# Two layers of a hybrid recurrent decoder: one gate product in another PSUM ring, output evictions of VectorE reordered

## The edit

The product z goes to a bank of Q and not of P, from the second block on; its place in Q's order is behind aG3 (the last attention product of the GLA heads) and ahead of U0, U1 and UG (the updates of the states). ScalarE's waits for it follow. On VectorE out00 and out01 are evicted ahead of the first part of the states' update (`dve_states1`), out10 between the two parts, and out11 ahead of the scan `dve_hscan`. Ahead of the change out00 and out01 came between the two parts, out10 behind the scan `dve_gscan`, and out11 behind `dve_hscan`.

```diff
+        def RZ(b):
+            return P if b == 0 else Q
...
             if inb:
-                P.plan("z", b)
+                RZ(b).plan("z", b)
...
             if b > 0:
-                act.wait_ge(*P.filled("z", b - 1))
+                act.wait_ge(*RZ(b - 1).filled("z", b - 1))
...
-            act.wait_ge(*P.filled("z", b))
-            ps = P.bank("z", b)
+            act.wait_ge(*RZ(b).filled("z", b))
+            ps = RZ(b).bank("z", b)
...
-            ins.then_inc(P.done("z", b), 1)
-            act.wait_ge(*P.emptied("z", b))
+            ins.then_inc(RZ(b).done("z", b), 1)
+            act.wait_ge(*RZ(b).emptied("z", b))
...
-            if ina:
-                dve_states1(a)
             if ino:
                 dve_out(o, 0, 0)
                 dve_out(o, 0, 1)
+            if ina:
+                dve_states1(a)
+            if ino:
+                dve_out(o, 1, 0)
             if ina:
                 dve_states2(a)
...
             if ino:
-                dve_out(o, 1, 0)
+                dve_out(o, 1, 1)
             if inb:
                 dve_hscan(b)
...
-            if ino:
-                dve_out(o, 1, 1)
...
-                pe.wait_ge(*P.before("z", b))
+                pe.wait_ge(*RZ(b).before("z", b))
                 for u in range(2):
-                    ins = mm(P.bank("z", b)[:, u * 256:(u + 1) * 256], w2b[:, b // 8, u * 128:(u + 1) * 128], rbT[:, :], True, True)
-                ins.then_inc(P.full, 1)
+                    ins = mm(RZ(b).bank("z", b)[:, u * 256:(u + 1) * 256], w2b[:, b // 8, u * 128:(u + 1) * 128], rbT[:, :], True, True)
+                ins.then_inc(RZ(b).full, 1)
```

More of the change, by code:

```diff
@@ L2158, in build @@
                 dve_s_fin()
+            if ino:
+                dve_out(o, 0, 0)
+                dve_out(o, 0, 1)
             if ina:
@@ L2161, in build @@
             if ino:
-                dve_out(o, 0, 0)
-                dve_out(o, 0, 1)
+                dve_out(o, 1, 0)
             if ina:
```

## What the kernel has to compute

```python
h = rmsnorm(x, norm_g)
p = einsum('btd,de->bte', h, w_in)
qa, fa, ia, za, qb, kb, vb, zb, rb, uc, zc = split(p)
# HGRN2 group: gated recurrence, 6 heads of 64x64
o_a = head_rmsnorm(gated_recurrence(silu(qa), k_a, ia, log_f, s_hg), ...) * silu(za)
# GLA group: the gates come from a rank-16 product
log_g = log_sigmoid(rb @ gla_w2 + gla_b2) / GLA_TAU
o_b = head_rmsnorm(gated_recurrence(qb * B_DK**-0.5, kb, vb, log_g, s_gla), ...) * silu(zb)
# S5 group: diagonal SSM, gelu, GLU
y_c = gelu(s5_ssm(uc, ...)); y_c = y_c * sigmoid(y_c @ w_glu + b_glu)
o_c = y_c * silu(zc)
out = einsum('bte,ed->btd', concat([o_a, o_b, o_c]), w_out)
return x + out, states
```

## The kernel as it stood

| | before |
|---|---|
| time, median of 3 runs | 933.74 us (928.53 to 958.31) |
| the profiled execution's own time | 927.08 us |
| its span, slowest core | 925.8 us |
| PE busy | 784.1 us (85%) |
| DVE busy | 589.8 us (64%) |
| ACT busy | 491.1 us (53%) |
| POOL busy | 277.5 us (30%) |
| granted TensorE clock, median of the dies | 0.901 and 0.900 |
| chain that ended last, by engine | PE 59%, DVE 18%, issue 9%, ACT 6% |

### Profiler output for the unedited kernel

How to read it: one execution, slowest core, us unless ns; L and a number is a source line. 1 busy time by engine, 2 the same in 40 slices (tenths; PEclk the granted TensorE clock), 3 DMA queues, 4 the chain that set the end, 5 groups by cost and what they waited for, 6 DMA issues and landing times.

```text
span 925.8 us, 23899 instructions; the slowest of 8 cores (915.8 to 925.8 us)
## 1 busy us (share of the span) xinstructions
PE 784.1 (85%) x8246; PEld 524.4 (57%) x8246; DVE 589.8 (64%) x1157; ACT 491.1 (53%) x927; POOL 277.5 (30%) x383
## 2 busy tenths in 40 slices
PE   0576598989989898998989898989989898989774
PEld 0454365765747565574757575765847465665531
DVE  5876736647474754668475656747676765666655
ACT  3383655636355555445555565737366555645443
POOL 7301212222213354453212222222214444541320
PEclk9887779999888988797999999999989989798787
DMA  8994363736245345439662562231314344250302
GB/s 186 188 210 106 49 121 92 127 83 131 85 61 149 110 128 124 145 101 203 223 178 70 170 159 68 93 84 47 113 33 121 102 144 117 70 157 17 106 13 101
DMA packets 112804, 106.14 MB, mean 115 GB/s; under 512 B 78400, under 2 KB 87504, under 8 KB 112288
## 3 DMA queue, kind: packets, MB, share of 16 engines
q1 hardware_dynamic: 98944, 67.41, 24.7%
q0 software_dynamic: 11728, 33.28, 19.7%
q10 hardware_dynamic: 2016, 3.93, 1.2%
HBM read 91.82 MB, written 34.02 MB: 136 GB/s over the span
## 4 chain that ended last, share of the span: by engine, by line
PE 59%; DVE 18%; issue 9%; ACT 6%; DMA 3%; POOL 2%; SPq 1%; DVEq 1%; ACTq 0%; POOLq 0%
PE P_bank L380 40%; PE Q_bank L380 17%; DVE xo L1530 3%; DVE wout L782 2%; DVE S L1450 2%; ACT L2045 2%; PE P_bank L432 1%; ACT gu L1254 1%; DVE S L1456 1%; DMA gF<-scr_g 1%; SPq L1135 1%; DMA scr_g<-g 1%; DVE attG L1413 1%; DVE gb L1444 1%; ACT ga L1241 1%
## 5 line engine op out<-in xcount | busy, mean ns | idle before, releaser
L380 PE MATMUL P_bank<-hT,win 128*128 128x256 bf16 x2432 | 296.5, 279 | 15.4 <-DVE xo L1530 13.6
L380 PEld LDWEIGHTS P_bank<-hT,win 128*128 128x128 bf16 x2432 | 235.2, 100 | 58.1 <-issue 19.6
L380 PE MATMUL P_bank<-wout,mixT 128*128 128x512 bf16 x512 | 134.5, 411 | 46.3 <-ACT gu L1254 32.8
L380 PEld LDWEIGHTS P_bank<-wout,mixT 128*128 128x128 bf16 x512 | 49.2, 103 | 115.6 <-issue 74.6
L380 PE MATMUL P_bank<-win,hT 128*128 128x512 bf16 (+1 forms) x512 | 109.1, 368 | 1.0 <-ACT vtok L1353 1.0
L1711 POOL TENSOR_TENSOR rs<-rs,sz 128x512 f32<-128x512 f32 x48 | 61.1, 1272 | 92.6 <-ACT rs L1340 87.1
L1396 DVE TENSOR_TENSOR hT<-P_bank,pp 128x1024 bf16<-128x1024 bf16 x32 | 39.2, 1225 | 71.1 <-PE P_bank L432 71.1
L380 PEld LDWEIGHTS P_bank<-win,hT 128*128 128x128 bf16 x512 | 52.2, 106 | 41.7 <-issue 20.7
L1656 POOL CAST SbH<-S 128x192 bf16<-128x192 f32 x48 | 17.6, 366 | 171.4 <-DVE S L1456 171.4
L1618 DVE SCALAR_TENSOR_TENSOR mixT<-Q_bank,pp,rs 128x256 bf16<-128x256 f32 x96 | 41.8, 476 | 38.0 <-POOL rs L1711 37.9
L1685 POOL TENSOR_TENSOR zz<-zz,ga 128x512 f32<-128x512 f32 x16 | 18.8, 1177 | 128.8 <-DVE ga L1572 128.7
(11 more groups left out here) (300 smaller groups left out, 1551.9 us busy)
## 6 DMA issues: line engine op xcount, KB each, us to landing
xt<-xp SPq DMA_DIRECT2D x16, 512.0 KB, 7.7
xo<-xp SPq DMA_DIRECT2D x16, 512.0 KB, 5.3
y<-xo SPq DMA_DIRECT2D x16, 512.0 KB, 4.7
xt<-y SPq DMA_DIRECT2D x16, 512.0 KB, 3.8
win<-w_in POOLq DMA_DIRECT2D x14, 512.0 KB, 13.1
xo<-y SPq DMA_DIRECT2D x14, 512.0 KB, 4.9
yp<-xo SPq DMA_DIRECT2D x14, 512.0 KB, 2.8
wout<-w_out POOLq DMA_DIRECT2D x8, 512.0 KB, 12.5
```

Of the source, the lines that this page charges most:

```text
L380: return pe.matmul(out, lhsT=lhsT, rhs=rhs, start=start, stop=stop, skip_group_check=True)
```

## A guess before measuring

TensorE was taken to set the pace mid-iteration, stopped by buffers, not data. The bank's 27 us and the evictions' 16 us made 43 at most; less 12 left 31 off an undisturbed 930: 900 us, 80% range 886 to 917.

## On the chip

Change in run time: -3.5%.

| | before | after |
|---|---|---|
| time, median | 931.13 us (4 runs, 928.09 to 958.31) | 899.03 us (4 runs, 892.56 to 900.38) |
| ratio of the two | | 0.9652, 95% interval 0.9581 to 0.9723 |
| the profiled execution's own time | 927.08 us | 898.62 us |
| its span, slowest core | 925.8 us (core 3) | 897.4 us (core 6) |
| PE busy | 784.1 us (85%) | 772.2 us (86%) |

In some executions, of the kernel before as of its variants, the cores of one die show a lower granted clock and the time is 1.4% to 7.2% longer (958.31 us is one of them); every ratio of this document, and every range of times given beside one, leaves them out.

A forecast was written before the change was run, and what follows sets the result against it.

The forecast's parts named there:

- out01 takes the bank of z and waits until ScalarE has read z: TensorE's output projection, mid-iteration: z in Q removes this wait, about 1.9 us an iteration, 14 times, 27 us.
- The reordered evictions should take away most of the 20.3 us ... I count 16 us: TensorE's 26 waits for VectorE's output evictions: out00, out01 leave once filled, out10 behind 2.5 us of state updates; 16 us.
- I expect some back ... I take off 12 us: Deduction of 12 us from 43 us at most: ScalarE moves forward less than TensorE, and its exponentials come late.
- The first reason given: Second layer: ScalarE idled only 1.00 us before evicting v0, so it advances less than TensorE; the sums hang on it.
- VectorE's HGRN2 scan, now behind the eviction of out11, makes ScalarE's exponentials late: Other reason for the 12 us deduction: the scan behind out11 moves ScalarE's exponentials late; no separate size given.
- The states ... ready when the o products begin: Before the o products: states end some 1.3 us later against TensorE, yet are still ready in time.
- The strongest way to the other side: Late state updates and scans make TensorE wait at o products and sums, plus lower clock: 925 us; within 2%, chance 0.17.

## Looking back

### Why the prediction was right, and which of its terms were not

The prediction was 900 us, some 31 us under 930; measured were 899.03 us, ratio 0.9652. The main cause of the gain is that z, the product of the GLA gates, no longer sits in the ring of three PSUM banks: a piece of the output (out01) had waited there for ScalarE to read z, 32.8 us in 14 waits, and no longer does. That is the cause which the prediction named first, but the bank alone gives all of the gain, where the prediction gave it 27 us, the new order of VectorE's evictions 16 us, and took 12 us off. That the sum came so close is in part luck.

**"out01 takes the bank of z and waits until ScalarE has read z": right, and the whole cause.** With z moved to Q and VectorE's order left alone the kernel took 0.9636 of the time before (895.7 to 899.6 us), which is the changed kernel's 0.9652 within the intervals. With that kernel and nothing but the wait put back it took 1.0032. The way the prediction found it carries: it asked what ended the wait (ScalarE's read of z, L1254), then what would hold TensorE next (VectorE's mixT, which the last quarter of the output needs), and counted the difference, 1.9 us for a hole of 2.05 us. In the changed kernel the last quarter of the output begins 0.15 us behind the end of mixT, as forecast. The size, 27 us, was too little: measured are some 34 us. With z moved alone, in the stretch from the GLU product to the o products idle time fell by 22.7 us (53.0 to 30.3, sums over 14 iterations) and TensorE's time at 1.2 GHz by 19 us (25 to 6), which by estimate gives about 9.5 us; together that is about the 31.9 us by which the stretch became shorter. The clock's share was no term of the sum. The row was there to be read: behind a wait of 3.64 us for z in the kernel before, six matmuls of the output took 2.72 us, where six take 1.46 us elsewhere:

```profile
671.49 1.46 PE L380 MATMUL P_bank<-wout,mixT 128*128 128x512 bf16 x6
676.59 2.72 PE L380 MATMUL P_bank<-wout,mixT 128*128 128x512 bf16 x6 [3.64 <-ACT gu L1254]
```

The Trainium skill, "TensorE: Matmul & The Clock Gate", A second HAM failure mode: psum-queue depth-cycling, says that short idle times of TensorE while it cycles through PSUM banks can make its clock swing between the full and the half rate, so that throughput is lost beyond the holes themselves. This case's trace agrees: the holes that went were waits for PSUM banks, and 19 us at the half rate went with them.

**"The reordered evictions should take away most of the 20.3 us ... I count 16 us": this step failed.** The 20.3 us were TensorE's waits for VectorE's evictions of the output. The waits did vanish, but the time did not. The order alone, with z in P, took 1.0065 of the time before (1.0028 to 1.0103), and on top of z in Q it brought nothing that can be measured (0.9652 against 0.9636): ahead of the o products it won 9.3 us (192.7 to 183.4 us), behind them it lost 13.1 us (497.1 to 510.2 us). What was missing has three parts. First, the same order delays VectorE's sum of the samples' states, and ScalarE's cast hangs on it: in six iterations TensorE now waits about 2 us for the cast, 11.3 us in all. Moving the sum ahead of the evictions took the changed kernel from 0.9652 to 0.9458, and the same move with the old order only from 0.9636 to 0.9599. Second, TensorE's idle time between the o products and the next GLU product grew, with the order added to z in Q, from 20.4 to 25.9 us over 14 iterations. Third, time at 1.2 GHz rose there by 17 us with the order alone and by 18 us with the order on top of z in Q. The first part is shown by the runs; why the clock falls more often with this order is not.

**"I expect some back ... I take off 12 us": the size fits, the reasons only in part.** The stretch from the o products to the next GLU product became 10.2 us longer. But the loss goes with the order alone: with z moved and the old order that stretch became 2.9 us shorter. The first reason given, that ScalarE's slack ahead of its eviction of v0 in the second layer is used up, is seen: in the iteration looked at the 1.00 us of idle time ahead of that eviction is gone and TensorE waits 1.00 us for it, and over the span the waits for VectorE's mixT at the sums rose from 4.5 us in 2 to 7.1 us in 6. That is a few microseconds. The second, that VectorE's HGRN2 scan, now behind the eviction of out11, makes ScalarE's exponentials late, is not settled: with out11 put back behind the scan that stretch was 5.3 us shorter in the profile, but the kernel took 0.9629, not to be told from 0.9652. The largest wait that came back, the 11.3 us at the samples' products, is in neither, since the samples' work between the evictions was not looked at.

**"The states ... ready when the o products begin": right but for little.** TensorE's waits for the cast of the states (SbH) came to 2.2 us in the whole span, 0.3 us of it in the 14 iterations and 1.9 us in the last block. **The strongest way to the other side**, 925 us by late states and scans and a lower clock, did not come for the change as a whole, but it is close to what the order did by itself: about 10 us won ahead of the o products, about 10 us lost behind them.

So the total was met by terms whose errors cancel: the bank was taken about 7 us too small (27 against 34 us), the order about 16 us too large, and the deduction of 12 us, a loss that came with the order alone, covered most of the difference.

### What to carry to other kernels

Ask of every wait for a buffer which engine reads it last and where that read stands in its program; a product that is read late must not sit in a short ring ahead of products that are wanted early, and one bank in another ring was worth 3.6% here. Moving evictions forward on an engine in program order moves everything else on it back: list what the displaced instructions feed (here a sum, a cast on the next engine, and a product) before a gain is counted. Count a hole on TensorE with the matmuls behind it at their measured length: beside 22.7 us of holes, slower matmuls cost some 9 us here.

### What the runs showed of the hardware

Removing 22.7 us of idle time on TensorE also removed 19 us at the half clock in the same stretch; removing six waits of about 2 us ahead of the o products took the time at the half clock from the first o product to the first v product from 29 to 9 us. In the runs that enter the ratios the mean granted clock of all cores changed by 0.012 at most within a kernel, and some schedules lie apart by more: 0.902 over 13 runs of the kernel before (0.897 to 0.905), 0.903 with z in Q and the wait put back, 0.916 with z in Q alone, and 0.882 over 10 runs with the eviction order alone (0.875 to 0.887). In the profile of the last one two cores of a die stood at a granted clock of 0.81 for about 160 us, a value between the two levels, while the other two cores of that die did not (core 1 was granted 1.00 from 285 to 305 us), and no core of the other seven profiles shows this value. Part of the 0.882 is this.
